# Waiting per pair of split activations in the first down block, and another place for the scaling of memory attention's probabilities

**Profile.** The page is one execution under the profiler, slowest core; times in us unless marked ns, Lnnn a source line. Parts: engine busy times, 40 slices in busy tenths (PEclk is TensorE's granted clock), DMA queues, the critical chain, the costliest instruction groups (busy, mean ns, idle before and its releaser), DMA issues.

```text
span 2106.6 us, 36977 instructions
## 1 busy us (share of the span) xinstructions
PE 1921.8 (91%) x14148; PEld 1735.4 (82%) x14148; DVE 1222.4 (58%) x1948; ACT 850.7 (40%) x1531; POOL 550.4 (26%) x601
## 2 busy tenths in 40 slices
PE   7999898989999999998998899777999999999992
PEld 6999798859999999987645644767999999999992
DVE  2788656663532433364255598325676676676674
ACT  2577443332322122231233134234555555555552
POOL 0220101100231033100200353014364364364362
PEclk9999999968999999999997799897999999999996
DMA  8421300242240433124601589029696696696673
GB/s 208 117 76 45 92 1 5 74 121 72 79 126 17 120 94 102 44 73 138 259 0 40 202 324 304 11 81 254 219 310 193 215 314 194 212 317 183 210 229 135
DMA packets 323798, 306.06 MB, mean 145 GB/s; under 512 B 20557, under 2 KB 306656, under 8 KB 319552
## 3 DMA queue, kind: packets, MB, share of 16 engines
q1 hardware_dynamic: 305044, 225.73, 36.5%
q0 software_dynamic: 18640, 78.72, 10.9%
HBM read 276.42 MB, written 28.14 MB: 145 GB/s over the span
## 4 chain that ended last, share of the span: by engine, by line
PE 57%; issue 22%; DVE 9%; POOL 4%; ACT 3%; DMA 1%; POOLq 0%; ACTq 0%; DVEq 0%
PE bank L1531 16%; PE bank L1527 8%; PE bank L680 5%; PE bank L684 5%; PE bank L682 5%; PE bank L1526 2%; POOL actL L3000 2%; DVE arena L2164 2%; PE bank L958 1%; POOL actH L2997 1%; PE bank L946 1%; PE bank L1437 1%; PE bank L1323 1%; PE bank L1322 1%; PE bank L1286 1%
## 5 line engine op out<-in xcount | busy, mean ns | idle before, releaser
L1531 PE MATMUL bank<-eh,ex_high 128*128 128x352 f32 x1232 | 353.3, 357 | 0.0
L1527 PE MATMUL bank<-eh,gu_pair_low 128*128 128x176 f32 x1408 | 319.8, 248 | 0.0
L1527 PEld LDWEIGHTS bank<-eh,gu_pair_low 128*128 128x128 f32 x1408 | 265.3, 192 | 0.0
L2346 DVE TENSOR_TENSOR gu_pair_low<-gu_pair,ex_high 128x1024 fp32r<-128x1024 f32 x176 | 217.0, 1238 | 48.9 <-ACT ex_high L2878 48.9
L1531 PEld LDWEIGHTS bank<-eh,ex_high 128*128 128x128 f32 x1232 | 233.5, 190 | 0.0
L684 PE MATMUL bank<-hH,w_low 128*128 128x260 f32 x1104 | 222.0, 283 | 0.0
L2878 ACT ACTIVATE ex_high<-gu_pair 128x1024 fp32r<-128x1024 f32 x176 | 179.5, 1049 | 33.9 <-DMA gu_pair<-in_we_up 24.8
L1531 PE MATMUL bank<-eact,ex_high 128*128 128x352 f32 x640 | 180.3, 355 | 0.0
L684 PEld LDWEIGHTS bank<-hH,w_low 128*128 128x128 f32 x1104 | 169.9, 188 | 0.0
L1527 PE MATMUL bank<-eact,down_pair_low 128*128 128x176 f32 x704 | 162.7, 246 | 0.0
L2412 ACT ACTIVATE arena<-bank 128x512 f32<-128x512 f32 (+4 forms) x176 | 76.0, 454 | 172.6 <-PE bank L1007 34.3
(11 more groups left out here) (546 smaller groups left out, 4219.4 us busy)
## 6 DMA issues: line engine op xcount, KB each, us to landing
down_pair<-in_we_down SPq DMA_DIRECT2D x32, 1408.0 KB, 13.0
gu_pair<-in_we_gate SPq DMA_DIRECT2D x40, 1024.0 KB, 9.4
gu_pair<-in_we_up SPq DMA_DIRECT2D x40, 1024.0 KB, 7.9
w_ring<-in_w_in_a SPq DMA_DIRECT2D x26, 512.0 KB, 4.1
w_ring<-in_w_gate SPq DMA_DIRECT2D x22, 512.0 KB, 3.8
w_ring<-in_w_up SPq DMA_DIRECT2D x22, 512.0 KB, 3.9
arena<-in_w_down SPq DMA_DIRECT2D x16, 704.0 KB, 5.7
slots<-arena POOLq DMA_DIRECT2D x4, 2560.0 KB, 19.1
```

Source lines behind the costliest of these rows:

```text
L1527: mm = pe.matmul(out[:, 0:SLOTS], low, x[:, 0, :], start=False, stop=False)
L1531: mm = pe.matmul(out[:, 0:2 * SLOTS], top, x.rearrange("p a b -> p (a b)"), start=False, stop=last)
L2346: dve.tensor_tensor(low, raw_block, top.bitcast(F32), ALU.subtract).then_inc(split, 1)
```

**Old kernel.**

| what | value |
|---|---|
| time, median of 3 runs | 2107.07 us (2106.66 to 2112.64) |
| the profiled execution: time | 2108.26 us |
| its span, first to last instruction | 2106.6 us |
| PE busy | 1921.8 us, 91% |
| DVE, ACT, POOL busy | 1222.4 us (58%), 850.7 us (40%), 550.4 us (26%) |
| DMA | 306.06 MB, mean 145 GB/s |
| mean granted clock of TensorE | 0.940 |

**Computes.**

```python
def swiglu(h, wg, wu, wd):
    return (jax.nn.silu(h @ wg) * (h @ wu)) @ wd
```

```python
def mem_attend(mq, mk, mv):
    s = jnp.einsum('bqhd,bkhd->bhqk', q, mk.astype(q.dtype)).astype(F32) * MEM_HD ** -0.5
    p = jax.nn.softmax(s, -1).astype(q.dtype)
    return jnp.einsum('bhqk,bkhd->bqhd', p, mv.astype(q.dtype)).reshape(B, S, MEM_DIM)
```

**Modification.** Three edits, none of which adds or takes away an instruction that computes.

1. The one wait before a part's down blocks is gone. In its place, in the first down block alone, PE waits ahead of each pair f for that pair's two halves.
2. In `memory_attention` (layer 1), DVE's `mem_norm` of head m goes ahead of `mem_maxima` of head m + 1. Head 3 is scaled between the keys of sample 6 and of sample 7.
3. The same in the written-out order of layer 0: head 0 is scaled ahead of `head_roots`, head 1 ahead of maxima 2 (and still behind `head_norm` 1), head 2 ahead of maxima 3, and head 3 between samples 6 and 7, which puts it ahead of `weights_low(26)` and of `head_norm` 4 and 5.

```diff
-                    pe.wait_ge(act_split, e * 2 * FB + 2 * FB + 1)
                     for i in range(KT):
...
                         for f in range(FB):
+                            if i == 0:
+                                pe.wait_ge(act_split, e * 2 * FB + 2 * (f + 1) + 1)
...
             def memory_attention(l):
 
                 mem_maxima(l, 0)
+                mem_norm(l, 0)
                 mem_maxima(l, 1)
-                for m in range(MH):
-                    mem_norm(l, m)
-                    for n in range(3 * m, min(3 * m + 3, NB)):
-                        mem_keys(l, n)
-                    if m + 2 < MH:
-                        mem_maxima(l, m + 2)
+                for n in range(3):
+                    mem_keys(l, n)
+                mem_norm(l, 1)
+                mem_maxima(l, 2)
+                for n in range(3, 6):
+                    mem_keys(l, n)
+                mem_norm(l, 2)
+                mem_maxima(l, 3)
+                mem_keys(l, 6)
+                mem_norm(l, 3)
+                mem_keys(l, 7)
                 mem_sample_max(l)
...
             for h in range(H):
                 head_gate(h)
+            mem_norm(0, 0)
             head_roots()
             mem_maxima(0, 1)
-            mem_norm(0, 0)
             for n in range(3):
                 mem_keys(0, n)
             head_norm(0)
             head_norm(1)
+            mem_norm(0, 1)
             mem_maxima(0, 2)
-            mem_norm(0, 1)
             for n in range(3, 6):
                 mem_keys(0, n)
             head_norm(2)
             head_norm(3)
+            mem_norm(0, 2)
             mem_maxima(0, 3)
-            mem_norm(0, 2)
-            for n in range(6, NB):
-                mem_keys(0, n)
+            mem_keys(0, 6)
+            mem_norm(0, 3)
+            mem_keys(0, 7)
             weights_low(26)
             head_norm(4)
             head_norm(5)
-            mem_norm(0, 3)
```

**After the run.** New time over old: 0.9908, so faster.

The changed kernel took 2089.69 us (median of 4 runs, 2086.77 to 2092.63) and the kernel before, run on the same chip, 2109.86 (4 runs). The ratio is 0.9908 [0.9891, 0.9925], so 19.4 us less [15.8, 23.0]. Timed again beside the experiments it gave 0.9917 [0.9904, 0.9930]. The forecast was 2087.3 in 2082 to 2098. The profiled execution of the changed kernel took 2086.77, with a span of 2085.1; that of the kernel before 2108.26, with 2106.6. Of these 21.5 us, 3.6 lie ahead of the first scores product of layer 0, where the change touches nothing (412.10 before, 408.48 now); in the other executions it starts anywhere from 407.4 to 415.7.

What follows compares the result with a forecast made beforehand. PE, busy 91% of the span, was taken to bound the kernel, so time returns only where it idles or runs slow. Terms 10.0 + 5.8 + 4.0 = 19.8 us off 2107.07 gave 2087.3, range 2082 to 2098.

Steps and rivals of the forecast that it cites:

- Edit 1: Turns from up to down blocks, both parts: closed gaps (6.8 us) and slow-clock tails (3.2) give 10.0 us less.
- Both gaps of 3.41: PE's wait ahead of the first down product in each part goes whole, 2 x 3.41 = 6.8 us.
- The tail of 1.6 per turn: First four down pairs take 4.50 us instead of 2.88 at the lower clock after idleness; 2 x 1.6 = 3.2 saved.
- The 20 waits: Added per-pair waits in the first down blocks (22 for 2) cost at most 0.2 us; taken as nothing.
- Edit 3, layer 0: Memory attention of layer 0: earlier scaling removes PE's waits at the transposes, 3.2 + 0.5 + 2.1 = 5.8 us.
- Edit 2, layer 1: Memory attention of layer 1: the stage ends 4.0 us earlier, of 5.3 us of waits; 0.5 and about 0.8 stay.
- The step that failed: Behind both memory attention stages everything waits on `mem_sample_out`, so their gains of 5.8 and 4.0 us are kept.
- the clock falls elsewhere: Rival, chance 0.04: shifted schedule makes PE's clock fall at other places, 1.6 us each; 16 more falls give 2112.9.
- layer 0's L1104 starts 5.8 earlier: Sign: layer 0's memory attention stage ends, at the start of the samples' output products, 5.8 us earlier.
- Exposed loads: Rival, chance 0.10: each new down-block wait exposes a weight load of 188 ns, 3.8 us less gain, 2091.1.
- DVE as bound: Rival, chance 0.13: DVE replaces PE as bound in memory attention; both stages' 9.8 us shrink, at worst 2097.1.
- Higher clock in memory attention: Rival, chance 0.09: closed gaps let PE run at full clock in both stages, 3.7 us more gain, 2083.6.

Runs made afterwards that it cites:

- the filler in the gap: Kernel before plus 28 unread matmuls on PE while it waits ahead of the first down block, the one wait kept; ratio 0.9992, 1.7 us less.
- 154: Changed kernel with the wait per pair in all 8 down blocks, 154 waits more; ratio 0.9917, beside 0.9917 for the changed kernel.
- head 3 late: Changed kernel with head 3 of layer 1 scaled behind the keys of sample 7 instead of between 6 and 7; ratio 0.9909.
- the filler before turn 3: Changed kernel plus three unread 512-column products on PE in layer 1's wait for head 3's scaling; ratio 0.9907.
- the filler before the scores: Changed kernel plus nine unread 512-column float32 products on PE in the wait before the samples' first scores; ratio 0.9943, 5.5 us slower than the changed kernel.
- memory alone: Kernel before with both memory attention edits (layers 0 and 1), the one wait ahead of the down blocks kept; ratio 0.9971, 6.1 us less.
- layer 1 alone: Kernel before with only layer 1's memory attention edit; ratio 1.0001, no difference.

**Why the prediction came out.**

**Edit 1: right, by its own steps.** Both gaps of 3.41 went whole, no wait stands at any pair, and the pairs have 0.40 from the first on. `part`, `to down` and `to l1` give 5.20 + 3.59 + 1.47 = 10.3 for the 10.0 forecast. The tail of 1.6 per turn was the clock after idleness: the filler in the gap took 1.5 of it away in part 0. The 20 waits cost nothing, as 154 cost nothing.

**Edit 3, layer 0: right, and 0.8 short.** All three waits at L1049 are gone and the stage is 6.60 shorter instead of 5.8. Of the 0.8, 0.6 lies in the first turn, 1.40 instead of 1.97 us for its eight transposes: PE arrives there without idling, while the level is still up. The forecast had valued the closed gaps at PE's idle time alone.

**Edit 2, layer 1: the stage right, for a partly wrong reason.** 3.87 for 4.0. But the waits that are left are 0.5 and 2.5, not 0.5 and 0.8. PE ran turn 0 in 1.20 instead of 1.97 and turn 2, at the full level, in 1.09. So it was at turn 3 by 1121.7, before DVE's chain of maxima 3 (1119.56), key 6 (1121.15) and norm 3 (1122.60) had ended. The forecast had placed that chain well: turn 3 starts 24.2 us behind the stage's first scores, for 24.5. What the clock gave went into a longer wait.

**The step that failed** is the sentence that the gain is kept because everything behind both stages waits on `mem_sample_out`. In layer 0 it holds (`to down` shows the down blocks' gain and nothing lost). In layer 1 the stretch behind it is at least 3.8 us longer in every kernel that holds the edit and leaves that stretch alone, and the edit alone timed at 1.0001. The 4.0 of the sum should have been near 0.4 (3.87 + 0.42 for the shorter `out`, less 3.84 in `route`). The forecast had priced such a thing as the rival "the clock falls elsewhere", but as chance and with a cost of 1.6 for a fall, and it did not look at the level behind the stage: there end, and the 24 records, at 3.13 and a level of 0.87 in the kernel before, had something to lose.

**Why the total was still close.** By stretches the change is worth 10.3 + 6.6 + 0.4 = 17.3. Measured are 19.4 [15.8, 23.0] and, timed again, 17.5 [14.8, 20.2]. The forecast's 19.8 is 2.5 above that sum: 0.8 missed in layer 0, 0.3 in edit 1, 3.6 too much in layer 1. Both intervals hold both sums, so the whole change's timing would have called every step right. A part of the agreement is luck in the start too: the forecast was taken off a median of 2107.07 for the kernel before, which with a fourth run is 2109.86. From there 19.8 less is 2090.1, and 17.3 less is 2092.6. And the sign "layer 0's L1104 starts 5.8 earlier" can't be read off the clock of the run: it started 10.2 earlier, of which 3.6 came from ahead of the stage.

**The rivals.** Exposed loads: excluded. DVE as bound: not in the change, though 4.1 us of DVE work more bring 1.4 back in the stage. Higher clock in memory attention: in part, and only locally (turn 0 in layer 0; turns 0 and 2 in layer 1). Over the whole stage of layer 0 the level hardly moved, 0.61 before and 0.62 now, although PE stands idle 0.6 us in it instead of 6.3. The windows of both stages, and 40 us of the changed kernel in which PE has not one gap:

```profile
412.10:468.53 56.43, 50.10 (x149) 28.68 (x148) 42.00 (x87) 23.29 (x59) 2.98 (x5) 0.61 0.50 143
...
408.48:458.31 49.83, 49.24 (x150) 27.94 (x149) 41.53 (x87) 22.73 (x59) 2.99 (x5) 0.62 0.57 162
405.00:445.00 40.00, 40.00 (x144) 23.82 (x143) 32.17 (x68) 15.86 (x41) 3.39 (x5) 0.68 0.74 210
```

So closing the gaps did not free the clock here. Slower elsewhere: it happened at one fixed place, for 3.9, not twelve times.

**What stays open.** What decides the level behind layer 1's stage. The lower level goes with edit 2 in every run that holds it whole. The higher one comes back when 3.93 us of idleness stand before turn 3. It does not come back with five more small products ahead of L1104, nor with work in place of the wait. In all these kernels PE is busy without a gap for the last 12 us ahead of the place. Nor does the moment order them: counted from the stage's first scores, L1104 ends after 38.3 us (filler), 42.5 (changed) and 44.6 (five more products) where the level stays down, and after 43.9 (head 3 late) and 46.8 (before) where it rises.

**What to carry to other kernels.**

Where an engine waits once for the last of many pieces, wait per piece: met waits between matmuls cost nothing here, and the idle gap of 3.41 us cost its own length and then half as much again at the lower clock. Before a gain in one stage is called kept, read the granted clock of the first stretch behind it: where that work ran at the higher level, moving it can give the gain back. And measure parts alone: a sum that agrees can hold one term that is nothing.

**What was not expected of the hardware.**

**A shorter stage made the next one slower, in all nine executions that hold edit 2 whole.** The same 24 records take 3.13 or 5.13 us depending on what happened 12 us and more before, although PE is busy without a gap from there on (granted clock 0.87 or 0.50 behind 3.00 of 3.00 busy us at 0.50).

**A busy PE is not at the full level.** The 64 two-column records of L1104 let the level go down from 1.00 over 0.74 to 0.50 with PE busy 9.00 of 9.00 us (the filler before turn 3). Forty us of layer 0 without any idle time have 0.68, the dense pairs at the turns to the down blocks 1.00. And over the filler before the scores, nine products of 512 columns, the level went from 0.50 to 1.00 with PE busy throughout, and it stayed there for the 48 records behind them.

**Some falls come by chance.** From part 1's first down product to layer 1's first scores the same code took 258.8 us in some executions and 262.1 in others. The 3.3 us are two stretches of 1.6 each, and both begin behind a wait of PE that both executions have: 3.7 us ahead of L1287 and 1.91 ahead of L1307. Behind the first of them the windows were, in the changed kernel and in the one without layer 1's edit, from like places in their row:

```profile
979.60:982.60 3.00, 3.00 (x16) 2.59 (x15) 0.00 (x0) 1.09 (x3) 3.00 (x3) 1.00 1.00 384
982.00:985.00 3.00, 3.00 (x8) 2.33 (x8) 0.00 (x0) 0.75 (x2) 3.00 (x3) 0.50 1.01 386
```

So 3.7 us of idleness are not always followed by the lower level; ahead of the down blocks 3.41 were, at all six turns of the three profiles that have the gap without a filler (before, memory alone, layer 1 alone): four pairs took 4.2 to 5.4 us there instead of 2.9. These falls and the start of layer 0's first scores (407.4 to 415.7 us) are larger than 3 us, which is why the timings can't tell so little.
